# Three passes of the output product, and a new order of the mixed chunks on VectorE

## The diff under test

The second pass of the output product is split in two: chunks 3, 4, 5, and then chunk 2 alone, which now closes each bank's sum. On VectorE the convolution that makes A's chunk 2 (`conv_a(b, 2)`) comes after B's chunks 1 and 2 (`out_b`) and not ahead of them.

```diff
@@ out_proj(b, tiles), TensorE
-                    for ks in ((0, 1, 6, 7), (2, 3, 4, 5)):
+                    for ks in ((0, 1, 6, 7), (3, 4, 5), (2,)):
                         for t in grp:
                             for half in range(2):
                                 for k in ks:
...
                                     i = pe.matmul(banks[t, half][:], lhsT=o[:, k, t * 128:(t + 1) * 128],
-                                                  rhs=wout[:, k, half * 512:(half + 1) * 512], start=(k == 0), stop=(k == 5))
-                                if ks[0] == 2:
+                                                  rhs=wout[:, k, half * 512:(half + 1) * 512], start=(k == 0), stop=(k == 2))
+                                if ks == (2,):
                                     fills(i, "out", b, t, half)
@@ vector_program, end of a block
                 out_b(b, 0)
                 conv_a_in(b, 2)
-                conv_a(b, 2)
                 out_b(b, 1)
                 out_b(b, 2)
+                conv_a(b, 2)
                 if nxt:
                     copy_h(*nxt[3])
```

## What the kernel has to compute

```python
def mixer_layer(x, ...):
    h = rmsnorm(x, g_norm)
    proj = h @ w_in                         # 1024 -> 3200 columns, for groups A, B, X
    out_a = bg_a * dwconv3(cg_a * v_a) * silu(z_a)                       # 384 channels
    out_b = silu(layernorm(dwconv31(a_b * sigmoid(g_b)))) * silu(z_b)    # 384 channels
    out_x = cross_attn(q, mk, mv) * silu(z_x)                            # 256 channels
    mixed = concatenate([out_a, out_b, out_x], axis=-1)                  # 1024 channels
    return x + mixed @ w_out                # then a final rmsnorm
# prompt: (8, 2048, 1024), memory of 256 tokens; sample: (128, 8, 1024) with states and caches
```

## The kernel as it stood

| | before |
|---|---|
| time, median of 3 runs (lowest, highest) | 378.15 us (377.49, 407.65) |
| the profiled execution: its time, its span on the slowest core | 377.41 us, 375.8 us |
| spans of the 8 cores | 369.5 to 375.8 us |
| TensorE matmuls busy | 319.8 us (85%) |
| VectorE busy | 240.2 us (64%) |
| ScalarE busy | 163.0 us (43%) |
| L505 (output product): busy; idle before it, of that put down to VectorE's L1071 | 56.6 us; 6.6 us, 3.5 us |
| L1124 (residual add of 512 columns), mean of one | 684 ns |
| L1115 (normalization), mean of one | 1223 ns |
| chain that ended last, by engine | TensorE 46%, VectorE 23%, issue 13%, DMA 9% |

### One profiled run, no edit

How to read it: one execution, slowest core, us unless ns; L and a number is a source line. 1 busy time by engine, 2 the same in 40 slices (tenths; PEclk the granted TensorE clock), 3 DMA queues, 4 the chain that set the end, 5 groups by cost and what they waited for, 6 DMA issues and landing times.

```text
span 375.8 us, 7265 instructions; the slowest of 8 cores (369.5 to 375.8 us)
## 1 busy us (share of the span) xinstructions
PE 319.8 (85%) x2365; PEld 162.8 (43%) x2400; DVE 240.2 (64%) x466; ACT 163.0 (43%) x350; POOL 64.1 (17%) x124
## 2 busy tenths in 40 slices
PE   0497277978998999999997999999979999989992
PEld 0363036434457445445453444445534444444440
DVE  0632274267999673279999732589996621688974
ACT  3554024298232234498252334793242323961331
POOL 3215870001210111001200221003002101001021
PEclk9999859889999999999999999999999999999998
DMA  6999999999959559696500278993001559600014
GB/s 182 281 329 308 260 255 209 166 207 208 143 119 231 166 118 320 142 247 213 135 35 0 105 144 185 221 292 62 0 3 56 183 143 241 222 3 0 2 54 169
DMA packets 26484, 59.75 MB, mean 159 GB/s; under 512 B 3280, under 2 KB 12128, under 8 KB 26432
## 3 DMA queue, kind: packets, MB, share of 16 engines
q1 hardware_dynamic: 19728, 46.07, 41.0%
q0 software_dynamic: 5856, 12.52, 20.6%
q10 hardware_dynamic: 864, 0.69, 0.7%
HBM read 57.38 MB, written 12.34 MB: 186 GB/s over the span
## 4 chain that ended last, share of the span: by engine, by line
PE 46%; DVE 23%; issue 13%; DMA 9%; ACT 3%; POOL 2%; SPq 1%; DVEq 1%; ACTq 1%; POOLq 0%
PE pb L417 23%; PE pb L505 12%; DMA stg<-w_in 7%; PE pb L430 3%; DVE acc L1062 3%; DVE hT L983 2%; DVE sza L1067 2%; DMA ud<-ubuf 2%; DVE p L1023 2%; DVE cb L1050 2%; DVE acc L1058 1%; DVE u L1101 1%; PE pb L517 1%; DVE yy L1095 1%; DVE u L1107 1%
## 5 line engine op out<-in xcount | busy, mean ns | idle before, releaser
L417 PE MATMUL pb<-hT,win 128*128 128x512 bf16 (+1 forms) x788 | 179.3, 381 | 6.6 <-DVE win L989 4.0
L417 PEld LDWEIGHTS pb<-hT,win 128*128 128x128 bf16 x816 | 78.9, 100 | 96.0 <-issue 13.9
L505 PE MATMUL pb<-wout,u 128*128 128x512 bf16 x249 | 56.6, 379 | 6.6 <-DVE u L1071 3.5
L816 ACT ACTIVATE yq<-stg 128x1024 bf16<-128x1024 f32 x17 | 18.0, 1057 | 57.8 <-DVE stg L1124 57.8
L505 PEld LDWEIGHTS pb<-wout,u 128*128 128x128 bf16 x256 | 24.7, 98 | 36.5 <-issue 9.4
L785 ACT ACTIVATE p<-pb,nmx 128x256 bf16<-128x256 f32 x64 | 30.0, 509 | 3.3 <-DVE nmx L1014 3.3
L1014 DVE TENSOR_REDUCE nmx<-pb 128x2 f32<-128x512 f32 x32 | 20.6, 685 | 14.7 <-PE pb L441 14.6
L1124 DVE TENSOR_TENSOR stg<-stg,pb 128x512 f32<-128x512 f32 x34 | 22.9, 684 | 11.2 <-PE pb L505 10.6
L1115 DVE SCALAR_TENSOR_TENSOR stg<-stg,rs,gfin 128x1024 f32<-128x1024 f32 (+1 forms) x18 | 21.9, 1223 | 10.8 <-POOL rs L1347 10.8
L404 PE MATMUL pb<-idb,xh 128*128 128x128 bf16 x136 | 12.1, 240 | 19.2 <-DVE xh L963 19.2
L1344 POOL TENSOR_SCALAR rs<-ss 128x1 f32<-128x1 f32 x17 | 5.0, 296 | 123.6 <-ACT yq L816 123.6
(11 more groups left out here) (147 smaller groups left out, 395.7 us busy)
## 6 DMA issues: line engine op xcount, KB each, us to landing
stg<-xp SPq DMA_DIRECT2D x16, 512.0 KB, 12.9
yp<-stg SPq DMA_DIRECT2D x15, 512.0 KB, 2.8
xpr<-xp SPq DMA_DIRECT2D x14, 512.0 KB, 9.0
stg<-w_in SPq DMA_DIRECT2D x13, 512.0 KB, 13.7
u<-ud SPq DMA_DIRECT2D x27, 135.0 KB, 4.6
win<-w_in POOLq DMA_DIRECT2D x3, 1024.0 KB, 27.8
stg<-w_mem SPq DMA_DIRECT2D x4, 512.0 KB, 11.8
wout<-w_out POOLq DMA_DIRECT2D x1, 2048.0 KB, 49.9
```

Source lines behind the costliest of these rows:

```text
L417: i = pe.matmul(p[:, cols], lhsT=win[:, c, k, :], rhs=hT[b % 2][:, k, cols], start=(k == 0), stop=(k == 7))
L505: i = pe.matmul(banks[t, half][:], lhsT=o[:, k, t * 128:(t + 1) * 128], rhs=wout[:, k, half * 512:(half + 1) * 512], start=(k == 0), stop= ...
L816: act.activation(out=yq[2], in_=x_res((b, t))[0], func=AF.Square, accum_out=ss2[:, n % 4:n % 4 + 1]).then_inc(c_sq2, 1)
```

## Measured

The kernel now needs 0.69% more time.

| | before | after |
|---|---|---|
| time, median of 19 runs each | 377.49 us | 380.05 us |
| ratio to before, 95% interval | | 1.0069 [1.0048, 1.0089] |
| profiled execution: spans of the 8 cores | 369.5 to 375.8 us | 372.2 to 381.3 us |
| L505, idle before it in all, slowest core | 6.6 us | 3.3 us |
| VectorE busy, slowest core | 240.2 us | 238.4 us |

A forecast was written before the change was run, and what follows sets the result against it. TensorE was taken to bound the kernel around the output product (85% busy), waiting for VectorE at three hand-overs. Block 0 adds 0, blocks 1 and 2 0.6 us each, block 3 0.3: +1.5 us, 379.6 us, range 377.9 to 381.3.

The forecast's parts named there:

- The win in the first group: Output product, blocks 1 and 2: third pass ends at 204.7 instead of 206.8; second group starts 1.2 us earlier.
- the ring of banks: Blocks 1 and 2: second group needs banks the first residual add empties, so it starts near 205.6, 1.2 us earlier.
- late banks: Second group, blocks 1 and 2: first bank full after 29 matmuls, not 20, 2.0 us later, delaying VectorE's chain to L585.
- The wait at L585: Blocks 1 and 2: TensorE waits 2 to 2.5 us for the copy of the sample's turned probabilities.
- The net of a block: Blocks 1 and 2: first group's win turns into a wait at L585; each block 0.6 us longer.
- The last block: Block 3: TensorE's wait only about 0.3 us, first adds 1.3 us later; last normalization starts 0.3 us later.
- The sum of the schedule: Whole kernel: 0.6 + 0.6 + 0.3 = +1.5 us, no change within 2%.
- The forecast's way to the slower side: VectorE's 2 us lag delays GLU outputs and B's convolution behind transfers; TensorE loses 2 us or more per block: 386.5 us.

## Afterwards

### Why the prediction held, and where its terms were off

The forecast was 379.6 us, no change within 2% and slightly slower; 380.05 us was measured, a ratio of 1.0069. That the two times are so close is in part luck: the forecast added 1.5 us to 378.15, the median of three runs of the kernel before, whose median over 19 runs is 377.49. The change itself was forecast at +1.5 us and measured at +2.6.

The main cause is the one it named. With the third pass, each bank of a group is full only when nearly all of the group's matmuls are done: the first bank of the second group of tiles after 29 matmuls, not 20. On VectorE two residual adds, a normalization and the copy for the sample's attention hang on that bank, and TensorE waits for this copy at L585 (`weighted_s`). That costs 1.67 us in each of blocks 1 and 2, more than the 1.1 and 0.7 us that the first group wins there. It was shown from both sides: with three passes left to the first group only, both blocks got 1.67 us shorter than with the change, and the kernel took 375.23 us, 0.5% faster than before (ratio 0.9952 [0.9918, 0.9985]); with three passes in the second group alone and VectorE's order as before, both blocks got 1.66 us longer than before and the kernel took 387.35 us beside 381.39 (ratio 1.0132 [1.0032, 1.0233], the lower clock behind the longer wait included).

Point by point:

- The win in the first group: forecast 1.2 us per block, capped by the ring of banks, since the second group needs the bank that the first residual add empties. TensorE does wait there, 0.59 us on L1124. With the late banks taken out of the second group, blocks 1 and 2 are 1.09 and 0.73 us shorter than before. Right in block 1, too large in block 2.
- The wait at L585: forecast 2 to 2.5 us in place of 0.72; it is 2.4 us.
- The net of a block: forecast +0.6 us; block 1 has +0.58, block 2 +0.94. The 0.36 us more in block 2 is an idle time of VectorE ahead of B's two chunks that block 1 does not have; the profile puts it down to nothing that it shows. Core 3 after the change, block 2:

```profile
273.85 0.17 DVE L1052 COPY cvh<-cb 128x2 f32<-128x2 f32 x1
274.37 1.29 DVE L1101 TENSOR_TENSOR u<-yy,szb 128x512 bf16<-128x512 f32 x2 [0.36 <-issue]
...
278.54 0.69 DVE L1071 TENSOR_TENSOR u<-acc,sza 128x512 bf16<-128x512 f32 x1
```

- The last block: forecast +0.3 us, it is -0.05. The forecast put TensorE's wait there at about 0.3 us, where the profile before shows 0.52; TensorE now ends 0.46 us earlier, and the last normalization starts 3.72 us behind the last matmul in place of 3.31, so that the two cancel.
- The sum of the schedule, +1.5 us, came out as +1.47, by luck in part: two errors of 0.35 us stand against each other.
- Missing was TensorE's clock, about 1 us. In the profiled execution the granted clock fell to 0.5 behind the wait of 2.4 us in 8 of 16 cases (8 cores, two blocks), at a price of 1.4 to 1.7 us each; before the change it did so in 3 of 16, behind the wait of 1.73 us in the product. Averaged over the cores that is (8 - 3) x 1.65 / 8 = +1.0 us, and +1.47 + 1.0 is the measured 2.6 us within its noise. That is a fit and no proof of the size, since the sum is an average over cores and the time is that of the slowest one; the mean of the cores over all runs is 375.1 us with the change and 373.1 before in another session, +2.0. With the wait filled by ten useless matmuls no fall was left, and the kernel took 377.62 us, a ratio of 1.0013 [0.9977, 1.0048], at an unchanged schedule. The Trainium skill describes the mechanism (TensorE: Matmul & The Clock Gate, "HAM oscillation — how this bites in real kernels"): a wait between bursts lets the gate fall back, and the next burst starts at half the clock. This case's traces agree on the fall, but not on how long a wait it takes: the section's example has waits for transfers of about 3 to 5 us, and here it came behind waits of 1.7 us (with one of 0.2 us close behind) and 2.4 us, on some of the cores.

The forecast's way to the slower side, VectorE's lag holding up the transfers for the convolution, does not come with the change: the stretch of TensorE's work that holds block 2's convolution (from L593, the sample's matmul behind block 1, to block 2's first L585) is 30.21 us on seven of eight cores and 31.3 us on one, before and after alike. It does appear once TensorE runs ahead: with `weighted_s` moved behind the next block's first projection, the slowest core lost up to 2.8 us in one wait for such a transfer, and the kernel took 378.74 us.

### What to carry to other kernels

More passes over a group of accumulators let a late operand come later, but they also close all accumulators at the end together; use them in the group that waits for the operand, and close banks one by one where all operands are there. Before a wait is attacked, follow the consumer's chain to the next wait of the bottleneck engine: what hangs on the last closing there decides. And price a longer idle wait of TensorE above its own length, since the clock behind it may halve.

### What the hardware showed

A wait of TensorE of about 2.4 us has two prices: in some cases its own length and nothing more, in the others 1.4 to 1.7 us of slower matmuls behind it. The fall followed the wait and not the code: at L585 with the change (2.4 us; 8 of 16), at L585 with late banks in the kernel before (2.4 us; 13 of 16), inside the output product with two passes everywhere (2.4 us in block 1, 2.7 us in block 2; 8 of 16), and there in the kernel before too (1.7 us; 3 of 16). It came at neither place where the waits at both were at most 0.8 us long (0 of 16, with three passes in the first group only), and not at L585 where the wait was filled with matmuls (0 of 16). Why it comes on some cores and not on others at the same wait was not tried. Ten added matmuls, 2.3 us of TensorE's time, brought the changed kernel from a ratio of 1.0069 [1.0048, 1.0089] to one of 1.0013 [0.9977, 1.0048], in another session.
